# Weight units loaded in two halves, each with a semaphore of its own

## The edit

A unit (but not the three that are parked in other buffers) is loaded as two transfers of half its columns, each with a semaphore of its own. `split_hi` waits before each piece for that piece's half; the plain products of queries and output projection wait for the half with their tile, those of the up tiles for the second half. If the slot's old unit has two split pieces and the same shape, the new first half is issued when the old first piece's low part is made, the second half when the second one's is; otherwise the first half waits for all of the old unit and the second follows at once.

```diff
-        def raw_loaded(u):
+        def raw_loaded(u, part):
             if u in PARKED:
                 return s_parked[PARKED[u]], 16 * (1 + len(PARKED_UP[PARKED[u]]))
-            return s_raw[SLOT_OF[u]], 16 * (USE[u] + 1)
+            loaded = USE[u] if (SLOT_OF[u], part) == (0, 0) else USE[u] + 1
+            return s_raw[SLOT_OF[u]][part], 16 * loaded
...
-                old = LAST_IN[u]
-                if old is not None:
-                    if NPIECES[old] == 2:
-                        for part in range(2):
+                old, w = LAST_IN[u], kt * n * P // 2
+                same = old is not None and UNITS[old][2:] == UNITS[u][2:]
+                for part in range(2):
+                    if old is not None and NPIECES[old] == 2:
+                        if same:
                             sp.wait_ge(*lo_ready(old, part))
-                    else:
+                        elif part == 0:
+                            sp.wait_ge(*lo_ready(old, 0))
+                            sp.wait_ge(*lo_ready(old, 1))
+                    elif old is not None and part == 0:
                         sp.wait_ge(s_mm, TILE0[old + 1])
-                sp.dma_start(raw_unit(u)[:, 0:kt * n * P], a[name][i]).then_inc(s_raw[SLOT_OF[u]], 16)
+                    at = slice(part * w, (part + 1) * w)
+                    sp.dma_start(raw_unit(u)[:, at], a[name][i][:, at]).then_inc(s_raw[SLOT_OF[u]][part], 16)
...
-                act.wait_ge(*raw_loaded(u))
...
-                for lo, hi in pieces(u) if part is None else pieces(u)[part:part + 1]:
+                for i, (lo, hi) in enumerate(pieces(u)):
+                    if part is not None and i != part:
+                        continue
+                    act.wait_ge(*raw_loaded(u, i))
                     F_(HI[:, u % PARTS, lo:hi], raw_unit(u)[:, lo:hi], ACT.Copy).then_inc(s_hi, 1)
...
-                    pe.wait_ge(*raw_loaded(u))
+                    pe.wait_ge(*raw_loaded(u, 1))
...
-                    pe.wait_ge(*raw_loaded(u))
+                    pe.wait_ge(*raw_loaded(u, i))
```

More of the change, by code:

```diff
@@ L414, in build @@
         s_late = sem("second_layer_inputs_loaded")
-        s_raw = [sem(f"raw_weights_loaded{i}") for i in range(RAWS + 1)]
+        s_raw = [[sem(f"raw_weights_loaded{i}_{part}") for part in range(2)] for i in range(RAWS + 1)]
         s_raw_first = sem("first_raw_weights_loaded")
@@ L549, in _ @@
                     sp.dma_start(RAW[:, 0, FIRST * P:half], a["w_second"]).then_inc(s_raw_second, 16)
-            sp.dma_start(RAW[:, 0, half:2 * half], a["w_third"]).then_inc(s_raw[0], 16)
+            sp.dma_start(RAW[:, 0, half:2 * half], a["w_third"]).then_inc(s_raw[0][1], 16)
             sp.dma_start(PAR[:, PB1:PFW], a["conv_par"]).then_inc(s_par, 16)
@@ L653, in _ @@
                     F_(HI[:, 0, FIRST * P:KT * P], RAW[:, 0, FIRST * P:KT * P], ACT.Copy).then_inc(s_hi, 1)
-            act.wait_ge(s_raw[0], 16)
+            act.wait_ge(s_raw[0][1], 16)
             lo, hi = pieces(0)[1]
```

## The program it belongs to

```python
for i in range(DEPTH):                      # DEPTH = 2, D_MODEL = 1024, D_FF = 2816
    h = _rmsnorm(x, norm_mix[i])
    if i % 2 == 0:  out, nh = _conv_module(h, hist, ...)      # 1024 -> 2048, GLU, conv of 31, 1024 -> 1024
    else:           out, nk, nv = _swa_mixer(h, ...)          # 16 heads, 4 KV heads, window of 128
    x = x + out
    h = _rmsnorm(x, norm_ffn[i])
    gu = h @ w_in                                             # _conv_ffn
    g, u = gu[..., :D_FF], gu[..., D_FF:]
    gc = _causal_dwconv(full, w_dw, b_dw)                     # full: history and g
    x = x + (jax.nn.silu(gc) * u) @ w_down
y = _rmsnorm(x, norm_final)
```

## The kernel as it stood

| | before |
|---|---|
| time, median of 3 runs | 513.33 us (513.14 to 513.72) |
| the profiled execution: time / span of its slowest core | 513.31 us / 511.5 us |
| spans of the eight cores | 509.0 to 511.5 us |
| granted TensorE clock, mean of each core | 0.996 to 0.998 |
| busy: PE / PEld / DVE / ACT / POOL | 97% / 91% / 76% / 63% / 27% |
| moved by DMA | 109.41 MB in 21153 packets, mean 214 GB/s |

### Its profile

One profiled execution on the slowest core, in us unless ns is written; L12 is line 12 of the kernel. 1 busy time (PEld: TensorE's weight loads), 2 busy tenths in 40 slices (PEclk: granted clock), 3 DMA queues, 4 the chain that ended last, 5 costly groups with the idle time before them and its releaser, 6 DMA issues.

```text
span 511.5 us, 11445 instructions; the slowest of 8 cores (509.0 to 511.5 us)
## 1 busy us (share of the span) xinstructions
PE 495.8 (97%) x4262; PEld 466.2 (91%) x4262; DVE 386.8 (76%) x793; ACT 321.1 (63%) x705; POOL 140.4 (27%) x241
## 2 busy tenths in 40 slices
PE   8999999999999999999999999999999999999993
PEld 5898999989999999999999999998789999998993
DVE  3989899889987877776764864458857888887994
ACT  5665454565578877767763552412766877787872
POOL 0000000020326554443450110232322455554020
PEclk9999999999999999999999999999999999999998
DMA  8999988950977776557884652487965869999961
GB/s 211 291 296 299 266 214 231 281 173 15 193 174 217 229 209 204 185 167 218 268 235 155 192 168 83 91 250 215 180 201 149 265 187 307 311 327 332 314 214 42
DMA packets 21153, 109.41 MB, mean 214 GB/s; under 512 B 3586, under 2 KB 6658, under 8 KB 10986
## 3 DMA queue, kind: packets, MB, share of 16 engines
q1 hardware_dynamic: 21098, 108.68, 73.3%
HBM read 107.23 MB, written 1.45 MB: 212 GB/s over the span
## 4 chain that ended last, share of the span: by engine, by line
PE 72%; issue 9%; POOL 6%; DVE 5%; DMA 5%; SPq 1%; ACT 1%; DVEq 0%; POOLq 0%; ACTq 0%
PE PS L1469 16%; PE PS L1471 15%; PE PS L1485 15%; PE PS L1579 7%; PE PS L1497 4%; DMA RAW<-in_w_taps 4%; POOL SL L1391 3%; PE PS L1735 3%; PE PS L1821 2%; PE PS L1546 2%; PE PS L1508 2%; POOL T L1402 2%; DMA X<-in_x 1%; PE PS L1770 1%; POOL GK L1400 1%
## 5 line engine op out<-in xcount | busy, mean ns | idle before, releaser
L873 DVE TENSOR_TENSOR LO<-RAW,HI 128x1024 bf16<-128x1024 f32 (+1 forms) x115 | 150.4, 1328 | 10.0 <-ACT HI L622 9.8
L622 ACT ACTIVATE HI<-RAW 128x1024 fp32r<-128x1024 f32 (+1 forms) x113 | 125.0, 1127 | 22.7 <-PE PS L1485 13.5
L1469 PE MATMUL PS<-HP,HI 128*128 128x260 f32 (+2 forms) x464 | 122.7, 297 | 0.0
L1471 PE MATMUL PS<-HP,HI 128*128 128x260 f32 (+2 forms) x464 | 117.5, 287 | 0.0
L1469 PEld LDWEIGHTS PS<-HP,HI 128*128 128x128 f32 x464 | 87.5, 188 | 0.9
L1471 PEld LDWEIGHTS PS<-HP,HI 128*128 128x128 f32 x464 | 87.4, 188 | 0.1
L1391 POOL TENSOR_TENSOR SL<-SL,RS 128x260 f32<-128x260 f32 (+1 forms) x44 | 53.2, 1208 | 64.4 <-ACT SL L754 64.4
L1485 PE MATMUL PS<-HB,LO 128*128 128x260 bf16 (+2 forms) x464 | 63.2, 278 | 0.0
L1485 PEld LDWEIGHTS PS<-HB,LO 128*128 128x128 bf16 x464 | 40.5, 97 | 9.2
L1469 PE MATMUL PS<-MIDH,HI 128*128 128x260 f32 x176 | 43.2, 286 | 0.0
L1471 PE MATMUL PS<-MIDL,HI 128*128 128x260 f32 x176 | 42.5, 282 | 0.0
(11 more groups left out here) (228 smaller groups left out, 1009.6 us busy)
## 6 DMA issues: line engine op xcount, KB each, us to landing
RAW<-in_w_in SPq DMA_DIRECT2D x37, 1024.0 KB, 6.6
RAW<-in_w_dn SPq DMA_DIRECT2D x14, 1408.0 KB, 8.6
RAW<-in_w_pw SPq DMA_DIRECT2D x11, 1024.0 KB, 14.3
TAPS<-in_w_taps SPq DMA_DIRECT2D x11, 704.0 KB, 12.0
RAW<-in_w_q SPq DMA_DIRECT2D x4, 1024.0 KB, 6.9
XRAW<-in_w_in SPq DMA_DIRECT2D x4, 1024.0 KB, 7.2
RAW<-in_w_o SPq DMA_DIRECT2D x3, 1024.0 KB, 5.8
XRAW<-in_w_dn SPq DMA_DIRECT2D x2, 1408.0 KB, 12.7
```

What stands on the lines that cost most here:

```text
L622: F_(HI[:, u % PARTS, lo:hi], raw_unit(u)[:, lo:hi], ACT.Copy).then_inc(s_hi, 1)
L873: v.tensor_tensor(LO[:, u % PARTS, lo:hi], raw_unit(u)[:, lo:hi], HI[:, u % PARTS, lo:hi].bitcast(F32), ALU.subtract).then_inc(s_lo, 1)
L1469: mm(out, HI[:, u % PARTS, w], hi[:, k, c:], start=k == 0, stop=False)
L1471: mm(out, HI[:, u % PARTS, w], lo[:, k, c:], start=False, stop=False)
```

## Expected

The prediction took TensorE, busy for 97% of the span, to bound the kernel. It took 0.8 us for the transition in the second layer from 513.3 us, with almost no cost for smaller packets: 512.5 us, range 510.6 to 514.5.

## Measured

The kernel now needs 0.75% more time.

| | before | after |
|---|---|---|
| time, median (lowest) | 513.72 us (513.14), 7 runs | 518.06 us (516.25), 7 runs |
| ratio after / before, 95% interval | | 1.0075 [1.0054, 1.0097] |
| profiled execution: time / span of its slowest core | 513.31 / 511.5 us | 517.32 / 515.5 us |
| spans of the eight cores | 509.0 to 511.5 us | 511.4 to 515.5 us |
| DMA packets | 21153 | 32386 |

A forecast was written before the change was run, and what follows sets the result against it.

The forecast's parts named there:

- TensorE can only win what it waits for because a half came late, and lose if the transfers become dearer: Whole kernel: matmuls and bytes loaded stay the same; TensorE, busy 97% of the span, can gain only from late weight halves.
- smaller packets cost almost nothing: All weight loads: rows of 8 KB become 4 KB, about 10,000 more packets, at almost no cost.
- The sum: Whole kernel: 513.3 us less 0.8 us gained at the second layer's transition, nothing added for transfers, gives 512.5 us.
- Its two means: DMA queue: 284 ns for a 5.15 KB packet over the whole run, 185 ns for 3.37 KB in the first 60 us.
- ScalarE's wait at the change from up- to down-projection goes, for 0.8 us: Second layer's transition: ScalarE's 2.41 us wait mostly vanishes; TensorE can recover about 1.1 us, of which 0.8 is counted.
- the wait for tap matrices at the start stays as it is: Start: TensorE's 0.8 us wait stays, since the queue is full and the bytes ahead of the taps are the same.
- the extra issues run on SyncE, off the path: Issue of the additional transfers: done by SyncE, off the path, with no time added to the sum.
- The way in which the forecast said it could be slower: Second layer's up-projection: 4 KB rows move less per ns, it starves, 3% of 73 us lost: 515.5 us; chance of slower 0.16.

## Review

### Why the prediction was wrong

The main cause of the 0.75% (518.06 us against 513.72 us) is the rate of DMA in the second layer's up-projection. A unit's two output tiles lie side by side in HBM, so a half is 4 KB out of every 8 KB, and read this way the DMA engines, busy 99% of the time, moved 308.0 GB/s instead of 318.0 (means of the eight cores, 425 to 464 us). With only that stage's units in halves the kernel took 517.08 us, 1.0069 [1.0054, 1.0084] of the time before; with all units in halves but these, 513.16 us, 0.9996 [0.9983, 1.0010].

This stage had little slack: TensorE took five units of 1 MB every 16.5 us, which is 318 GB/s, and where more was asked for, the DMA engines reached 334 with whole units and 321 with halves. As 321 is still above 318, the mean rate alone doesn't explain the loss. The halves come unevenly: for some microseconds at a time the rate fell to about 160 to 280 GB/s, and ScalarE then waited up to 4.18 us for a half, which reached TensorE as a wait of 1.75 us. That these spells outlast what lies ready in the five slots is an inference from these numbers.

That the place in HBM is to blame, and not the number of transfers or the length of their rows, was shown with most of that stage's float32 products left out, so that DMA alone set its pace: whole units 511.82 us and 334 GB/s, halves 516.39 us and 321 GB/s, the same halves stored one after the other in HBM 509.98 us and 336 GB/s, without the slow spells. The full kernel with contiguous halves was timed only where TensorE's clock was too low for DMA to matter (552.13 us, beside 552.68 before). How the memory comes to be slower for every second 4 KB no run shows.

The Trainium skill, "DMA: Bandwidth & Descriptors", section "Latency and other measured facts", tells of copies between HBM tensors that slow down with the rows' pitch at large powers of two (207 GB/s at 512 KiB, 103 at 4 MiB), and advises a padding of a few KiB or contiguous tiles. Here 4 KB rows at a pitch of 8 KB lost 3%, and contiguous halves cured it, as the page advises; whether the cause is the same no run shows. The padding was run, but only where DMA set no limit.

Point by point:

- That TensorE can only win what it waits for because a half came late, and lose if the transfers become dearer: right, and the second came true.
- That smaller packets cost almost nothing, by 18 bytes per ns for mean packets of 5.15 and 3.37 KB: right for the packets, and this is the step where the forecast failed, since it stood for the price of the whole transfer. One transfer a unit with rows of 4 KB took 513.26 us, ratio 1.0002 [0.9987, 1.0018], at 317.9 GB/s. Rows of the same length, taken from HBM with a gap of 4 KB after each, moved 308.0. The sum priced the length of a row and not where the next one lies, and so put the transfers at nothing where they cost 3.9 us (517.08 us with only that stage in halves, beside 513.14). Its two means were also not of the stage that lost: there whole units moved 318 GB/s, 20 bytes per ns for each of the 16 engines. The Trainium skill, "DMA: Bandwidth & Descriptors", section "Why small descriptors are slow (HBM only)", states some 3 cycles for a packet beside one for each 32 bytes; by that I estimate 1.2% for 4 KB against 8 KB. The runs show none of it: 336 GB/s with 4 KB, 334 with 8 KB, both with DMA as the limit.
- That ScalarE's wait at the change from up- to down-projection goes, for 0.8 us: the mechanism was right. With the up-projection whole and the rest in halves, ScalarE's wait of 2.41 us and TensorE's of 0.46 and 0.62 us were gone. In that profile the cores were 1.1 to 2.2 us quicker from the first tap products to the end than in the profile before, but the median time was the same (513.16 us beside 513.14), so the gain wasn't kept in every execution. In the full change the waits at this transition are there again: TensorE's 0.6 us for a high part stands on all eight cores.
- That the wait for tap matrices at the start stays as it is: in the profile after it grew from at most 1.3 us to 1.3 to 2.9 us, and on three cores 22 matmuls after it took 4.1 to 4.4 us instead of 2.69, at the lower clock. In another execution with the same halves at the start it was 0.6 to 1.6 us, and without them 0.4 to 1.5. On the two slowest cores of the profile after, the start accounts for 3.1 and 3.6 us of their delay. With the same start and the up-projection whole the median was as before, but there a loss of up to the 1.1 to 2.2 us gained at the transition could lie hidden. How much of the start belongs to the change is not settled.
- That the extra issues run on SyncE, off the path: borne out by the kernel with contiguous halves, which has all of them and is the quickest of its three.
- The way in which the forecast said it could be slower (4 KB rows move less, 3% of the up-projection is lost, 515.5 us) named the right stage and the right fall of the rate (308.0 against 318.0 GB/s is 3.1%), but gave it too small a chance (0.16 for any slowdown over 0.2%). It blamed the rows' length, which is not the cause, so the match of the rate is luck; and the time lost was 4.3 us, about twice the 2.2 us that it reckoned from that rate.

### What to carry to other kernels

Cutting a transfer changes what is read from HBM, not only when it lands: give each piece a contiguous block in HBM, and compare the rate in the stretch where DMA is nearly always busy before counting on an earlier start. Where a stage's bytes per TensorE time come near the rate that the DMA engines reach (here 318 of 334 GB/s), a loss of rate for a few microseconds can become a loss of time, though TensorE shows no wait for DMA before the change. And packets should be priced from rows with the same access pattern: a mean over other transfers doesn't show what new ones will cost.

### What the runs showed of the hardware

- 4 KB out of every 8 KB of HBM: 321 GB/s where whole rows reached 334 and contiguous halves of the same packet size 336 (means of six cores, with all eight running). The loss came in spells of some microseconds at about 160 to 280 GB/s.
- A busy share of 0.99 of the DMA engines wasn't their limit: with it whole units moved 318 GB/s in the kernel before, and 334 at a share of 1.00 when TensorE asked for more.
- Two transfers of 64 partitions each, with rows of 8 KB, moved only 221 to 228 GB/s on the eight cores with the DMA engines busy all the time, against 315 to 323 for one transfer of 128 partitions; the kernel took 562.62 us. Why wasn't looked into.
- A wait of 2.2 to 2.9 us of TensorE was followed on three of eight cores by products at the lower clock; on others, waits of 2.1 to 2.6 us were not.
